# The last group of experts written out on its own, with its loads and mixes in another order

**Profiler page.** One profiled execution on the slowest core, in us unless ns is written; L12 is line 12 of the kernel. 1 busy time (PEld: TensorE's weight loads), 2 busy tenths in 40 slices (PEclk: granted clock), 3 DMA queues, 4 the chain that ended last, 5 costly groups with the idle time before them and its releaser, 6 DMA issues.

```text
span 1443.1 us, 19987 instructions
## 1 busy us (share of the span) xinstructions
PE 1259.4 (87%) x8413; PEld 650.8 (45%) x8413; DVE 450.6 (31%) x887; ACT 223.4 (15%) x465; POOL 49.5 (3%) x36
## 2 busy tenths in 40 slices
PE   9999999999999998997787778787888777778777
PEld 7888888888788862222222122122222122122222
DVE  4322128674211043322321421232232232133132
ACT  3111232312000042110111011011001001011101
POOL 0000003141000001000000000000000000000000
PEclk9999999999999999998999998899899999899999
DMA  9965443659298349999999999999999999999997
GB/s 342 348 224 182 138 132 121 214 195 357 84 348 337 117 183 427 433 428 429 432 431 434 430 432 431 430 434 431 435 430 432 431 430 434 431 434 425 429 428 295
DMA packets 97601, 503.61 MB, mean 349 GB/s; under 512 B 5166, under 2 KB 75494, under 8 KB 81046
## 3 DMA queue, kind: packets, MB, share of 16 engines
q1 hardware_dynamic: 89746, 494.33, 84.4%
q10 hardware_dynamic: 7508, 8.06, 1.6%
q0 software_dynamic: 304, 0.61, 0.2%
HBM read 496.42 MB, written 6.59 MB: 349 GB/s over the span
## 4 chain that ended last, share of the span: by engine, by line
PE 55%; DMA 41%; DVE 2%; ACT 1%; issue 1%; SPq 1%; ACTq 0%; DVEq 0%
PE bank L695 30%; DMA ring<-in_w_gate 16%; DMA ring<-in_w_up 13%; DMA ring<-in_w_down 10%; PE bank L969 9%; PE bank L1009 4%; PE bank L909 2%; PE bank L1027 2%; DMA ring<-in_w_in 1%; PE bank L1024 1%; PE bank L1046 1%; DVE xa L1811 1%; PE bank L1040 1%; PE bank L986 0%; PE bank L786 0%
## 5 line engine op out<-in xcount | busy, mean ns | idle before, releaser
L969 PE MATMUL bank<-ring,bc 128*32 128x512 f32 x2048 | 272.3, 666 | 91.8 <-DMA ring<-in_w_gate 59.8
L695 PE MATMUL bank<-bc,ring 128*128 128x264 f32 x1536 | 350.9, 387 | 1.7 <-ACT cat L1177 1.3
L695 PEld LDWEIGHTS bank<-bc,ring 128*128 128x128 f32 x1536 | 288.1, 190 | 52.2 <-issue 2.3
L1811 DVE TENSOR_TENSOR xa<-xa,bank 128x512 f32<-128x512 f32 x192 | 119.8, 683 | 242.9 <-PE bank L1027 195.4
L969 PEld LDWEIGHTS bank<-ring,bc 128*32 128x32 f32 x2048 | 63.6, 118 | 268.1 <-issue 192.2
L695 PE MATMUL bank<-cat,ring 128*128 128x264 f32 x512 | 116.0, 387 | 0.0
L695 PEld LDWEIGHTS bank<-cat,ring 128*128 128x128 f32 x512 | 96.6, 190 | 19.0 <-issue 2.9
L1825 DVE COPY bc<-bank 128x512 f32<-128x512 f32 x32 | 22.1, 692 | 213.3 <-PE bank L969 213.3
L1009 PE MATMUL bank<-ring,cat 128*32 128x512 f32 x488 | 66.6, 666 | 20.0 <-DMA ring<-in_w_down 19.4
L909 PE MATMUL bank<-cat,bc 128*32 128x512 f32 x512 | 61.4, 597 | 13.5 <-DVE xa L1811 13.5
L1009 PE MATMUL bank<-ring,xa 128*32 128x512 f32 x512 | 61.4, 597 | 6.5 <-DVE bc L1828 3.3
(11 more groups left out here) (290 smaller groups left out, 986.3 us busy)
## 6 DMA issues: line engine op xcount, KB each, us to landing
ring<-in_w_gate SPq DMA_DIRECT2D x24, 4096.0 KB, 31.1
ring<-in_w_up SPq DMA_DIRECT2D x24, 4096.0 KB, 31.2
ring<-in_w_down SPq DMA_DIRECT2D x24, 4096.0 KB, 32.6
ring<-in_w_in SPq DMA_DIRECT2D x23, 2048.0 KB, 14.2
ring<-in_w_up SPq DMA_DIRECT2D x16, 2048.0 KB, 21.8
ring<-in_w_gate SPq DMA_DIRECT2D x15, 2048.0 KB, 30.1
ring<-in_w_down SPq DMA_DIRECT2D x13, 2048.0 KB, 29.8
ring<-in_w_out SPq DMA_DIRECT2D x8, 2048.0 KB, 16.6
```

What stands on the lines that cost most here:

```text
L695: m = pe.matmul(bank[n % 3][:, 0:T], w[:, k, (i % TPU) * P:(i % TPU + 1) * P], src[:, k, :], start=n_k == 0, stop=n_k == KT - 1)
L969: m = pe.matmul(bank[b][c * C:(c + 1) * C, :], xeT[j % 2][:, k, :], w[:, x, :], start=i == 0 and x < 4, stop=i == 1 and x >= 4, skip_group ...
L1811: V.tensor_tensor(xa[:, t, cols], xa[:, t, cols], bank[to[n]][:, :], ALU.add).then_inc(mix_added, 1)
```

**Starting point.**

| what | value |
|---|---|
| time, median of 3 runs | 1444.44 us (1444.07 to 1444.69) |
| span of the profiled execution | 1443.1 us |
| busy: TensorE (PE), VectorE (DVE), ScalarE (ACT) | 1259.4, 450.6, 223.4 us |
| HBM traffic over the span | 349 GB/s, 503.61 MB |
| DMA share in slices of the expert stage | 0.9 or more until the last slice, there 0.7 |
| chain that ended last, by engine | PE 55%, DMA 41%, DVE 2% |

**Computes.**

```python
def expert_block(args):
    xblk, e = args
    return (jax.nn.silu(xblk @ w_gate[e]) * (xblk @ w_up[e])) @ w_down[e]
...
y = grouped_experts(x, e_idx, w.astype(x.dtype), w_gate, w_up, w_down)   # top 2 of 32 experts for each token
...
x += HierMoE(RMSNorm(x))
```

**Patch.** The last group gets code of its own on every engine; the loop runs one group less, and its bound is computed on the chip. In the last group down of expert 2 is loaded and multiplied before gate and up of expert 3, and the mixes of experts 1 and 2 come before these as well. There is no gather for a next group, and the next selection is left out. The last expert's mixes go in the order below; rows 1 are finished in PSUM. SyncE issues all eight stores of the prompt rows, and GpSimd the four of the sample rows. SyncE loads the last group in whole matrices, the last one in three parts.

```diff
@@ loads
+LAST_LOADS = [b for b in LOADS if b not in (("d", 2), ("d", 3))]
+LAST_LOADS[LAST_LOADS.index(("d", 1)) + 1:LAST_LOADS.index(("d", 1)) + 1] = [("d", 2)]
+LAST_LOADS.append(("d", 3))
+END_BANKS = (5, 6, 7, 2)
@@ SyncE, last group and stores
-                for m in range(UPG):
...
-                    if m < UPG - 1:
-                        stream_unit(NG - 1, m, s)
-                        continue
...
+            for n in range(UPG // 2):
+                s, to, src = pair(NG - 1, end, before_end, n, LAST_LOADS)
+                if n < UPG // 2 - 1:
+                    sp.dma_start(to, src).then_inc(slot_full[s], 16)
+                    sp.sem_inc(slot_full[s + 1], 16)
+                    continue
+                for sem_, part in ((slot_full[s], slice(0, UNIT)), (slot_full[s + 1], slice(UNIT, UNIT + UNIT // 2)),
+                                   (end_in, slice(UNIT + UNIT // 2, 2 * UNIT))):
+                    sp.dma_start(to[:, part], src[:, part]).then_inc(sem_, 16)
...
+            for t, n in ((0, 0), (0, 1), (1, 0), (0, 2), (1, 1), (0, 3), (1, 2), (1, 3)):
+                sp.wait_ge((end_added, end_row_moved)[t], n + 1)
                 cols = slice(512 * n, 512 * n + 512)
-                sp.dma_start(y[0][:, cols], xa[:, 0, cols]).then_inc(y_stored, 16)
-            added((2, last), 0)
-            for n in range(4):
-                sp.dma_start(outs["y_sample"].rearrange("b o d -> b (o d)")[:, n * 512:(n + 1) * 512],
-                             xa[n * C:n * C + NB, 2, 0:512]).then_inc(y_stored, 16)
+                sp.dma_start(y[t][:, cols], xa[:, t, cols]).then_inc(y_stored, 16)
@@ TensorE
+                def last_expert(e):
+
+                    pe.wait_ge(xe_ready, 2 * e + 2)
+                    pe.wait_ge(act_ready, e)
+                    for x in (EG - 3, EG - 2):
+                        pe.wait_ge(ye_copied, e - EG + 2 + x)
+                        pe.wait_ge(gateT_copied, e - EG + 2 + x)
+                        if x == EG - 2:
+                            adds_done((1, x - 1))
+                        mix((0, x))
+                        mix((2, x))
+                        adds_done((0, x))
+                        mix((1, x))
+                        if x == EG - 3:
+                            adds_done((1, x), -2)
+                            turn_gate(EG - 2)
+                            adds_done((2, x))
+                            down(EG - 2, 0)
+                            down(EG - 2, 1)
+                    for kind in "gu":
+                        for i in range(2):
+                            unit_products(EG - 1, kind, i)
+                    fold(e)
+                    adds_done((1, EG - 2))
+                    turn_gate(EG - 1)
+                    residual(0)
+                    residual(1)
+                    residual(3)
+                    pe.wait_ge(hidden_ready, e + 1)
+                    residual(2)
+                    turn_hidden(e)
+                    pe.wait_ge(act_ready, e + 1)
+                    down(EG - 1, 0)
+                    down(EG - 1, 1)
+                    pe.wait_ge(ye_copied, e + 1)
+                    pe.wait_ge(gateT_copied, e + 1)
+                    for n in range(4):
+                        rows_ = slice(n * C, (n + 1) * C)
+                        if n == 1:
+                            for x in range(4):
...
+                            m.then_inc(end_mixed, 1)
+                        if n == 3:
+                            for x in range(4):
...
+                            pe.wait_ge(end_sample, 1)
+                        pe.matmul(bank[END_BANKS[n]][:, :], gateT[rows_, 0, :], ye[rows_, :], start=True, stop=True
+                                  ).then_inc(end_mixed, 1)
...
-            with pe.Fori(1, npass * NG) as it:
+            with pe.Fori(1, end) as it:
                 experts(it, False)
+            experts(end, False, True)
@@ ScalarE
-                act.dma_start(y[1][:, cols], xa[:, 1, cols]).then_inc(y_stored, 16)
+            experts(end, False, True)
@@ GpSimd
+            pool.wait_ge(end_sample, 1)
+            for n in range(4):
+                pool.dma_start(outs["y_sample"].rearrange("b o d -> b (o d)")[:, n * 512:(n + 1) * 512],
+                               xa[n * C:n * C + NB, 2, 0:512]).then_inc(ys_stored, 16)
```

More of the change, by code:

```diff
@@ L96 @@
 LOAD_AT = {b: 2 * n for n, b in enumerate(LOADS)}
+LAST_LOADS = [b for b in LOADS if b not in (("d", 2), ("d", 3))]
+LAST_LOADS[LAST_LOADS.index(("d", 1)) + 1:LAST_LOADS.index(("d", 1)) + 1] = [("d", 2)]
+LAST_LOADS.append(("d", 3))
+LAST_AT = {b: 2 * n for n, b in enumerate(LAST_LOADS)}
 FIRST_LOADS = (10, 11, 9, 12, 13, 14, 15)
@@ L126 @@
 MIX_BANKS[(2, EG - 1)] = (5,)
+LAST_STEPS = [(t, j) for j in range(EG - 1) for t in (0, 2, 1)]
+LAST_BY, _n = {}, 0
+for _s in LAST_STEPS:
+    _n += 1 if _s[0] == 2 else 4
+    LAST_BY[_s] = _n
+END_BANKS = (5, 6, 7, 2)
 ROW_BANKS = (0, 1, 3, 4)
@@ L172, in build @@
         pages = sb("pages", [1, NPAGES], I32)
-        npass_sb = sb("npass_sb", [1, 1], I32)
+        npass_sb = sb("npass_sb", [1, 4], I32)
         xT_dram = nc.dram_tensor("xT_scratch", [P, KT, T], F32).ap()
@@ L426, in build @@
         end_in = sem("end_in")
+        end_mixed = sem("end_mixed")
+        end_sample = sem("end_sample")
+        end_added = sem("end_added")
+        end_row_mixed = sem("end_row_mixed")
+        end_row_moved = sem("end_row_moved")
+        ys_stored = sem("ys_stored")
         down_half = sem("down_half")
@@ L530, in stream_unit, with expert_used @@
                 sp.dma_start(ring[:, s, :], source(g, m)).then_inc(slot_full[s], 16)
-            def expert_used(m, it):
-                (kind, j), i = LOADS[m // 2 % len(LOADS)], m % 2
+            def expert_used(m, it, loads=LOADS):
+                (kind, j), i = loads[m // 2 % len(LOADS)], m % 2
                 if i == 0 and kind != "d":
@@ L539, in expert_used, with pair @@
                     sp.wait_ge(done, it * EG + (j + 1))
+            def pair(g, it, it_before, n, loads=LOADS):
+                s = slot_of(NFRONT + 2 * n)
+                kind, j = loads[n]
+                if 2 * n < SLOTS:
+                    expert_used(2 * n + 1 - SLOTS + UPG, it_before, LOADS)
+                else:
+                    expert_used(2 * n + 1 - SLOTS, it, loads)
+                src = {"g": wg, "u": wu, "d": wd}[kind][bass.ds(g, 1), :, j, :].rearrange("o p n -> p (o n)")
+                to = ring[:, s:s + 2, :].rearrange("p a n -> p (a n)")
+                return s, to, src
             def pairs(g, it):
                 for n in range(UPG // 2):
[L544 to L551, removed]
+                    s, to, src = pair(g, it, it - 1, n)
+                    sp.dma_start(to, src).then_inc(slot_full[s], 16)
                     sp.sem_inc(slot_full[s + 1], 16)
-                sp.sem_inc(end_in, 16)
             for m in range(SLOTS):
@@ L580, in _ @@
                 stream_unit(0, m, s)
-            sp.sem_inc(end_in, 16)
             with sp.Fori(1, NG - 1) as g:
                 pairs(g, g)
-            sp.wait_ge(routed, 1)
+            sp.wait_ge(routed, 3)
             npass = sp.value_load(npass_sb[0:1, 0:1], min_val=1, max_val=MAXPASS)
+            end = sp.value_load(npass_sb[0:1, 1:2], min_val=NG - 1, max_val=MAXPASS * NG - 1)
+            before_end = sp.value_load(npass_sb[0:1, 2:3], min_val=NG - 2, max_val=MAXPASS * NG - 2)
             with sp.If(npass > 1):
-                pairs(NG - 1, NG - 1)
@@ L589, in _ @@
                 with sp.Fori(1, npass) as r:
-                    with sp.Fori(0, NG) as g:
+                    pairs(NG - 1, r * NG - 1)
+                    with sp.Fori(0, NG - 1) as g:
                         pairs(g, r * NG + g)
-            with sp.Else():
-                for m in range(UPG):
[L594 to L598, removed]
-                    if m < UPG - 1:
-                        stream_unit(NG - 1, m, s)
-                        continue
-                    src = source(NG - 1, m)
-                    sp.dma_start(ring[:, s, 0:UNIT // 2], src[:, 0:UNIT // 2]).then_inc(slot_full[s], 16)
-                    sp.dma_start(ring[:, s, UNIT // 2:], src[:, UNIT // 2:]).then_inc(end_in, 16)
@@ L606, in _ @@
-            y = outs["y_prompt"].rearrange("o (t p) d -> (o t) p d", p=P)
[L607 to L612, removed]
-            for n in range(4):
-                added((0, last), n - 3)
-                cols = slice(512 * n, 512 * n + 512)
-                sp.dma_start(y[0][:, cols], xa[:, 0, cols]).then_inc(y_stored, 16)
-            added((2, last), 0)
-            for n in range(4):
-                sp.dma_start(outs["y_sample"].rearrange("b o d -> b (o d)")[:, n * 512:(n + 1) * 512],
-                             xa[n * C:n * C + NB, 2, 0:512]).then_inc(y_stored, 16)
@@ L622, in _ @@
-            sp.wait_ge(y_stored, 192)
+            for n in range(UPG // 2):
```

(171 more changed lines are left out.)

**Effect.** The kernel needs nearly the same time, 0.26% more.

The changed kernel takes 1447.93 us (median of 10 runs, 1447.51 to 1450.13); the kernel before, on the same chips, 1444.38 (10 runs). The ratio is 1.0026, 95% interval 1.0018 to 1.0034: slower by 0.26%, some 3.6 us. The profiled span grew by 3.0 us, from 1443.1 to 1446.1.

A forecast was written before the change was run, and what follows sets the result against it. The weight stream bounds the kernel until the fourth expert's gate arrives, then up sets the end. Plus 3.1, minus 0.7, minus 0.5: about 1.9 if the clock falls, 0.3 if not; plus 1.0 taken, so 1445.4 us, range 1441.3 to 1448.8.

The forecast's parts named there:

- The chain from up: From the fourth expert's up landing near 1419.4 us, products, copy, fold, turns, residuals and down were to end at 1433.7.
- The end behind the last down: After the last down product, copy, mixes, adds and stores were to shrink from 10.9 to about 10.4 us.
- The clock term: At the fourth expert's up products: TensorE idles some 5 us before them, and a fallen clock adds 1.6 us.
- The stream: In the weight loads up to the last landing: whole pairs may stream 0.6% faster, giving 0.7 us back.

**Why the prediction was right in its range and forecast too small a loss.**

**The main cause.** The change hangs the end of the kernel on the fourth expert's up, which now lands at 1418.7 us as one 4 MB load, and the work behind that landing became longer than it had to be. Of the 3.0 us by which the profiled span grew, 1.2 arise before the end of the last down product and 1.8 behind it. Before, such work ran while weights were still landing (residuals from 1414.6 us on, when the last load, issued at 1392.9, was still on its way until 1429.6). Three places, each worth about 1.5 us in the profiles: gate turn and residuals between the fold and the turn of the hidden rows (14.7 us from up's landing to the end of the last down, 13.0 when they are moved into waits); the last mixes dealt out one block at a time with the sample rows in between (12.7 us behind the last down, 11.2 with the old order alone); and up counted only as a whole pair (down ends 1.5 us earlier with two halves). Undoing the first two, with rows 1 stored by ScalarE again, brings the ratio from 1.0026 to 1.0004; adding the third, to 0.9995, interval 0.9986 to 1.0004. With all three undone the kernel takes the time of the kernel before: of what the change was made for, the third expert's down and mixes in waiting time and one gather less, no gain shows beyond the noise. Whether the order of the loads would pay by itself stays open: a kernel with the old loads and this mended end wasn't run.

**The time and the range.** 1445.4 us was forecast, 1.0 slower than before, in a range of 1441.3 to 1448.8; the kernel took 1447.93, some 3.6 slower. "Within 0.2%" had the highest chance at 0.52; the ratio is 1.0026, slower, which had 0.30.

**The chain from up was right.** Up was to land at 1419.4, and 0.7 earlier if whole pairs stream faster; it landed at 1418.71, and between 1418.7 and 1420.2 in the five profiles that load it whole. The chain was summed as products 3.7, copy and fold 1.9, gate turn and residuals 4.2, hidden turn and copy 1.0 and down 3.5, 14.3 us. The trace shows 14.66 us.

**The end behind the last down was the term that failed.** It was to shrink from 10.9 to 10.4 us, on the grounds that GpSimd takes the sample stores and that eight stores on SyncE, at 0.53 each, fit. It grew to 12.7. The price of 0.53 was read from four stores in 2.13 us of the kernel before, but each of these issues took only 0.33 to 0.34 (least, median and most in ns):

```profile
L617 SPq DMA_DIRECT2D out_y_prompt<-xa x4: 332/338/344, 1434.9 to 1436.7; - x4
```

They came 0.6 us apart, at the pace of VectorE's four adds (2.48 us). The prediction had counted stores and not asked when the rows are ready. In the changed kernel 6.57 us pass from the first of the eight issues to the end of the last, and 1.7 of them SyncE waits for the second block of rows 0. With the mixes in the old order it issued the same eight in 4.49 us and the end was 11.2. The number of stores on SyncE is not the cause: with four of them back on ScalarE's queue the ratio stayed 1.0026. The Trainium skill, "DMA: Bandwidth & Descriptors", section "Issuing engines are not separate DMA queues", says that starting DMAs on several engines saves only the issue time; the trace agrees, with no gain in time from the second queue.

Not all of the miss is the order. With all three places undone the end behind down is still 11.5 us, not 10.4. There GpSimd's sample stores end the chain: from the last add to the end of the span it is 6.6 us, where it was 5.3 with these stores on SyncE. A kernel with the sample stores back on SyncE wasn't run, so this part stays open.

**The clock term was not due in the profiled execution.** 1.6 us were added for the case that the clock falls, because TensorE would idle 5 us before up. It idled 1.23 us, and up's products took 3.64 at a granted clock of 1.00 (the 2.4 GHz level). Gate had landed near 1409.0, but its products began only at 1413.89, behind the third expert's down and mixes. Part of that delay was a slow down product, at a mean granted clock of 0.62, between the two levels of 1.2 and 2.4 GHz (of the last three columns the clock is the first):

```profile
1402.40:1408.30 5.90, 5.87 (x40) 1.34 (x32) 0.00 (x0) 0.49 (x1) 0.00 (x0) 0.62 1.03 444
```

The size was right where the clock did fall: in the profile of the kernel with the old order of the mixes, gate's products began at 1412.26, TensorE idled 3.03 us before up, and the products took 5.34 at 0.68. A gap alone does not settle it, though. In the kernel before, the prediction took two gaps with slow products and passed over this one of 3.06 us, whose half took 1.92:

```profile
1366.10 1.92 PE L969 MATMUL bank<-ring,bc 128*32 128x512 f32 x16 [3.06 <-DMA ring<-in_w_gate]
```

The forecast of plus 1.0 lay between the sum with the clock term, 1.9, and without it, 0.3; so 0.7 us of it stood for a fall that the profiled execution doesn't show. That it made up for part of the 2.3 us missed at the end is luck.

**The stream** was to end 0.7 us earlier; by issue and landing it ended near 1428.5 us instead of 1429.6, about 1 us earlier (the prediction had taken 1428.9 for the latter). That is off the path: the last down began some 1.2 us after its last weights had landed.

**What to carry to other kernels.**

When loads are put in another order, list the work that is serial behind the last operand that anyone waits for, and take out of it all that doesn't need that operand; the end of the stream may then not be the bound any more. At the end of a kernel ask first when each output block is ready, then how it is stored; here it paid to finish the large blocks first and the small sample rows last. A load that is counted in whole holds back the work on its first half: here two halves brought the end of the last down forward by 1.5 us.

**What the runs showed of the hardware that was not expected.**

One mix on 32 rows by itself took 1.12 us (its two recorded matmuls), and four of them on the four different groups of 32 rows, one behind the other, took 1.14 together. The Trainium skill, "TensorE: Matmul & The Clock Gate", section "Why this matters for your kernels", says that matmuls on few rows run concurrently when each lies in another group of 32 rows; the trace agrees. Dealt out among others they lose part of that: all twelve mixes of the last expert took 4.1 us in the changed kernel (1434.04 to 1438.10) and 3.0 in fours (1435.90 to 1438.89).

The issue of one and the same 256 KB store took from 0.34 to 1.32 us on SyncE's queue in the changed kernel. The first, at 1435.91 with the DMA engines idle, took 0.34; the longest, at 1439.82, fell in a stretch in which they were 0.9 busy. What makes it long the runs don't show.
